# First mixing stage: a spare landing place for the fourth weight unit, a new order of splits, products dealt anew, and mean, centring and squares in halves

## The chip, the cores and the metric

The kernel runs on one core of a Trainium2 chip. The metric is the device time of one execution in microseconds (us); it is the median of several executions. TensorE (PE, with its weight loads as PEld), VectorE (DVE), ScalarE (ACT) and GpSimd (POOL) each work through a queue of their own in order; SyncE (SP) only issues transfers. The five meet at semaphores.

## The reference

Input `x` is 256 tokens by 1024 channels, all in float32. It passes one block of a first kind and two of a second. What the change touches is the mixing stage of the first block:

```
h = rms_norm(x, norm1_g); proj = h @ w_in            # 1024 -> 2560
q, k, v, u = split(proj)                              # 512, 512, 512, 2*512
attn = causal softmax attention, 8 heads of 64, after QK norm and rotary
a, g = halves of (u + glu_b);  h = a * sigmoid(g)
h = causal depthwise conv, 31 taps, 512 channels;  h = silu(layer_norm(h))
x = x + concat(attn, conv) @ w_out
```

After it come a gated feed-forward layer, then feed-forward layers and two other attention stages with their norms. The second block's `lam` is made of four 64-vectors (`even_lambda_2`) whose two products are summed during this first stage.

## The kernel before

**Weights in units.** Every weight matrix is cut into units of 128 x 2048 floats (1 MB). Unit n goes through four hands. SP loads it into one of three places of `raw` (`n % RAWS`). ACT copies it, rounded, to `w_hi` (`split_hi`, L473 in the line numbers of the profile). DVE subtracts to get `w_lo` (`split_lo`, L1892). PE multiplies with three products per tile: high by high, high by low, low by high. SP's load of unit n waits until DVE has split unit n-3 (`lo_done`), since that frees its place. Six places of `w_hi` and `w_lo` follow (`SLOTS`).

**The first stage.** Units 0 to 3 are the gated convolution's (g and a, twice two), 4 to 9 keys, queries and values, 10 to 13 the output projection. PE takes units 0 and 1 by `by_channels_first` and `by_channels_second`, 2 and 3 by `by_channels`, 4 to 9 by tiles of 128 tokens, two per unit, with attention work written out by hand between them (`mix_first` of the tensor block). PE writes unit 2 into the PSUM bank that unit 0 used, so it waits for ACT's `gate(0)`, the sigmoid of unit 0 (L697). DVE's `glu(1)` (L2215) multiplies by it and fills `hpad`, the padded input of the convolution.

**The convolution.** It is 4 groups of 128 channels by 31 taps. Group 1, and group 3's first 20 taps, are products on ACT (`taps`, L710, L714), which POOL adds (L1039 one group, L1042 two). ACT may be at most two products ahead of POOL. Group 0 and group 2's first 27 taps are multiply-adds on DVE (L2198, L2201), in the order of the list `DVE_TAPS`: 58 instructions, each waiting for the one before it on the same group. The rest are matmuls on PE (`conv`, L1783) with diagonal matrices that POOL builds (`build`, L1054). When all is summed (`side_ok`), PE forms the mean over channels (L1832), DVE subtracts it (L2309), ACT squares (L790), PE sums the squares (L1838), POOL takes the root (L980), PE spreads it (L1844), DVE scales (L2319), ACT applies silu (L797).

**Order on the engines.** No scheduler is at work: each engine's order is written out in its own `mix_first` (PE, ACT, DVE, POOL). `split_to(n)` means "split all units below n here". `mean_square(r)`, `rope_begin`, `rope_sum`, `rope_end` are the QK norm and rotary of one unit on DVE (L2225 to L2245); POOL's `root(r)` (L980) gives the norm's factor. `turned(u)` on PE (L1424) transposes the result. Before the stage, DVE's `setup()` waits for POOL's loads of the rotary table, the two norm gains and `lam_in` (`setup_in[1]`), sums the products of `lam_in` (L2559) and multiplies the tables (L2567); POOL's first `build` waits for that too.

Of the kernel before, what the change touches and what calls it, by code (L numbers as in the profile page):

```python
# [20 lines left out]
P = 128  # L21
# [42 lines left out]
def build(nc, a, out, phases):  # L64
    stack = ExitStack()
    with stack:
# [50 lines left out]
        lam_in, qk_g = wv(9472, 256), wv(9728, 2, 64)  # L117
# [120 lines left out]
        raw_in = [sem(f"raw_in{i}") for i in range(RAWS)]  # L238
        half_in = sem("half_in")
# [140 lines left out]

        def raw_view(n, w, by_rows=False):
            v = raw[:, n % RAWS, 0:KT * w]
            return v.rearrange("p (r n) -> p r n", r=2) if by_rows else v.rearrange("p (k n) -> p k n", k=KT)
# [35 lines left out]
        def _(sp):  # L419
            def load(n, src, width=UC, by_rows=False, turn=0):  # L420

                if n >= RAWS:
                    sp.wait_ge(lo_done, n - RAWS + 1 + SLOTS * turn)
                sp.dma_start(raw_view(n, width, by_rows), src).then_inc(raw_in[n % RAWS], 16)
# [32 lines left out]
        def _(act):  # L457
# [9 lines left out]
            def split_hi(n, width=UC, turn=0):  # L467

                act.wait_ge(raw_in[n % RAWS], 16 * (n // RAWS + 1) + turn * (16 * SLOTS // RAWS))
# [3 lines left out]
                nc.scalar.activation(w_hi[:, n % SLOTS, 0:w], raw[:, n % RAWS, 0:w], ACT.Copy).then_inc(hi_done, 1)  # L473
# [78 lines left out]
            def edge(ph):  # L552
                if ph["take"] == "input":
# [8 lines left out]
                    split_to(2)  # L562
                    act.wait_ge(params_T, 2)
# [123 lines left out]
            def mix_first(ph):  # L687
# [278 lines left out]
        def _(pool):  # L966
# [21 lines left out]
            pool.dma_start(lam_in, a["even_lambda_2"][0].rearrange("a b -> (a b)").partition_broadcast(P)).then_inc(setup_in[1], 16)  # L988
# [123 lines left out]
        def _(pe):  # L1112
# [620 lines left out]
            def mix_first(ph):  # L1733
# [133 lines left out]
        def _(dve):  # L1867
# [20 lines left out]
            def split_lo(n, width=UC, turn=0):  # L1888
# [3 lines left out]
                nc.vector.tensor_tensor(w_lo[:, n % SLOTS, 0:w], raw[:, n % RAWS, 0:w], w_hi[:, n % SLOTS, 0:w].bitcast(F32),  # L1892
# [7 lines left out]
            def split_pieces(n, pieces):  # L1900

                for i in pieces:
                    dve.wait_ge(hi_done, n + 1)
                    at = slice(i * UNIT // 4, (i + 1) * UNIT // 4)
                    ins = nc.vector.tensor_tensor(w_lo[:, n % SLOTS, at], raw[:, n % RAWS, at], w_hi[:, n % SLOTS, at].bitcast(F32), ALU.subtract)
# [277 lines left out]
            def mix_first(ph):  # L2183
# [5 lines left out]
                dve.wait_ge(setup_in[2], 16 * 2)  # L2189
# [109 lines left out]
                taps(5)  # L2299
                group_sums(L, 4)  # L2300
                taps(8)
# [326 lines left out]
```

## Time and profile before

| | |
|---|---|
| median of 3 runs | 1287.15 us (1286.68 to 1287.18) |
| profiled execution | 1286.3 us, span 1284.5 us |
| TensorE clock granted, mean | 0.998 |
| PE busy | 1275.7 us (99%) |
| DVE busy | 837.8 us (65%) |
| ACT busy | 676.7 us (53%) |
| POOL busy | 119.9 us (9%) |

A timeline row says when a group began, how long it took, on which engine and line, and in brackets how long the engine had sat idle before it and what released it. The stage that changes spans about the first 110 us. A matmul row's duration is longer than the distance to the next one, because matmuls overlap; on PE the distance between starts is what counts.

### The profile page before, as it was taken

How to read it: one execution, taken by the hardware profiler on the slowest of the kernel's cores; microseconds unless marked ns; L12 is line 12 of the kernel's file. 1: busy time of each engine (PE TensorE's matmuls, PEld its weight loads, DVE VectorE, ACT ScalarE, POOL GpSimd, SP SyncE). 2: the span in 40 equal slices, each digit the busy share in tenths (PEclk: the TensorE clock that was granted, in tenths of full speed). 3: DMA queues.
4: the chain of work that ended last, by engine and by line, in shares of the span. 5: the costliest groups of instructions: out<-in, count | busy, mean ns of one | idle time of the engine just before them, and what ended most of it. 6: DMA issues, size and time to landing. Idle time of an engine off the chain costs nothing.

```text
span 1284.5 us, 18324 instructions
## 1 busy us (share of the span) xinstructions
PE 1275.7 (99%) x7092; PEld 1091.4 (85%) x7092; DVE 837.8 (65%) x1102; ACT 676.7 (53%) x904; POOL 119.9 (9%) x135
## 2 busy tenths in 40 slices
PE   9999999999999999999999999999999999999998
PEld 8978888888888888887888888888888877888886
DVE  6997655565655548898765556655565776675552
ACT  6876554443544435656564444544454665564441
POOL 4860000000000000022000000000002120000000
PEclk9999999999999999999999999999999999999999
DMA  9526765563765553527565554675553755475530
GB/s 282 172 83 194 252 209 196 196 212 119 242 200 187 186 153 119 177 85 244 197 230 182 185 190 162 201 258 196 194 186 127 242 160 165 150 238 186 184 144 33
DMA packets 174352, 234.96 MB, mean 183 GB/s; under 512 B 4352, under 2 KB 154128, under 8 KB 174289
## 3 DMA queue, kind: packets, MB, share of 16 engines
q1 hardware_dynamic: 170368, 223.52, 52.9%
q0 software_dynamic: 3184, 9.37, 2.4%
q10 hardware_dynamic: 736, 1.19, 0.3%
q8 instruction: 43, 0.70, 0.2%
q14 instruction: 21, 0.16, 0.0%
HBM read 233.03 MB, written 1.05 MB: 182 GB/s over the span
## 4 chain that ended last, share of the span: by engine, by line
PE 93%; POOL 2%; DVE 2%; ACT 1%; issue 1%; DMA 0%; DVEq 0%; SPq 0%; POOLq 0%; ACTq 0%
PE psum L1225 23%; PE psum L1121 15%; PE psum L1122 14%; PE psum L1123 14%; PE psum L1233 12%; PE psum L1246 2%; PE psum L1188 2%; PE psum L1187 2%; PE psum L1186 2%; POOL ws L1042 2%; PE psum L1250 1%; PE psum L1457 1%; PE psum L1348 1%; PE psum L1505 1%; PE psum L1470 1%
## 5 line engine op out<-in xcount | busy, mean ns | idle before, releaser
L1892 DVE TENSOR_TENSOR w_lo<-raw,w_hi 128x2048 fp32r<-128x2048 f32 (+1 forms) x200 | 457.7, 2294 | 86.1 <-ACT w_hi L473 84.7
L473 ACT ACTIVATE w_hi<-raw 128x2048 fp32r<-128x2048 f32 (+1 forms) x212 | 403.5, 1907 | 35.5 <-PE psum L1123 13.7
L1225 PE MATMUL psum<-t_both,w_hi 128*128 128x512 f32 x1280 | 304.8, 390 | 0.0
L1225 PEld LDWEIGHTS psum<-t_both,w_hi 128*128 128x128 f32 x1280 | 237.4, 188 | 47.4
L1121 PE MATMUL psum<-w_hi,f_hi 128*128 128x512 f32 x488 | 192.8, 395 | 0.0
L1123 PE MATMUL psum<-w_hi,f_lo 128*128 128x512 f32 x488 | 190.2, 390 | 0.0
L1122 PE MATMUL psum<-w_lo,f_hi 128*128 128x512 f32 x488 | 190.1, 389 | 0.0
L1121 PE MATMUL psum<-w_hi,t_both 128*128 128x512 f32 (+2 forms) x464 | 165.8, 357 | 0.1
L1123 PE MATMUL psum<-w_hi,t_both 128*128 128x512 f32 (+2 forms) x464 | 162.4, 350 | 0.0
L1122 PE MATMUL psum<-w_lo,t_both 128*128 128x512 f32 (+2 forms) x464 | 162.2, 350 | 0.0
L1233 PEld LDWEIGHTS psum<-t_both,w_lo 128*128 128x128 f32 x1280 | 158.8, 192 | 3.1
L1233 PE MATMUL psum<-t_both,w_lo 128*128 128x256 f32 x1280 | 159.8, 283 | 0.0
L588 ACT ACTIVATE ws<-psum 128x512 f32<-128x512 f32 x40 | 23.9, 597 | 255.6 <-PE psum L1233 255.6
L2059 DVE TENSOR_TENSOR ws<-psum,ws 128x512 f32<-128x512 f32 x40 | 27.6, 691 | 195.5 <-ACT ws L588 195.5
L980 POOL TENSOR_TENSOR st<-st,minus_half 128x1 f32<-128x1 f32 (+3 forms) x35 | 31.2, 891 | 1074.5 <-DVE st L1939 764.0
L1123 PEld LDWEIGHTS psum<-w_hi,f_lo 128*128 128x128 f32 x488 | 91.6, 188 | 19.3
L1121 PEld LDWEIGHTS psum<-w_hi,f_hi 128*128 128x128 f32 x488 | 91.6, 188 | 18.6 <-issue 0.5
L1122 PEld LDWEIGHTS psum<-w_lo,f_hi 128*128 128x128 f32 x488 | 91.7, 188 | 18.1
L1121 PEld LDWEIGHTS psum<-w_hi,t_both 128*128 128x128 f32 x464 | 87.7, 189 | 14.9 <-issue 3.8
L1123 PEld LDWEIGHTS psum<-w_hi,t_both 128*128 128x128 f32 x464 | 87.7, 189 | 11.7
L1122 PEld LDWEIGHTS psum<-w_lo,t_both 128*128 128x128 f32 x464 | 87.8, 189 | 10.4
L684 ACT ACTIVATE ws<-ws,st 128x128 f32<-128x128 f32 x80 | 35.4, 444 | 19.1 <-DVE st L2162 19.1
(217 smaller groups left out, 1296.2 us busy)
## 6 DMA issues: line engine op xcount, KB each, us to landing
raw<-in_ffn_wg SPq DMA_DIRECT2D x44, 1024.0 KB, 5.6
raw<-in_ffn_wu SPq DMA_DIRECT2D x44, 1024.0 KB, 5.4
raw<-in_ffn_wd SPq DMA_DIRECT2D x44, 1024.0 KB, 5.1
raw<-in_even_w_in SPq DMA_DIRECT2D x12, 1024.0 KB, 5.3
raw<-in_odd_w_in SPq DMA_DIRECT2D x12, 1024.0 KB, 5.3
raw<-in_w_gate SPq DMA_DIRECT2D x11, 1024.0 KB, 5.5
raw<-in_w_up SPq DMA_DIRECT2D x11, 1024.0 KB, 5.4
raw<-in_w_down SPq DMA_DIRECT2D x11, 1024.0 KB, 5.0
```

Source lines behind the costliest of these rows:

```text
L473: nc.scalar.activation(w_hi[:, n % SLOTS, 0:w], raw[:, n % RAWS, 0:w], ACT.Copy).then_inc(hi_done, 1)
L684: nc.scalar.activation(p_buf[:, h % 2, lo:hi], s_buf[:, h % 2, lo:hi], ACT.Exp, scale=-1.0, bias=L["nmax"][:, c:c + 1], accum_out=L["sum"] ...
L980: nc.gpsimd.tensor_tensor(v, v, minus_half[:, 0:1].broadcast_to([P, v.shape[1]]), ALU.pow).then_inc(rstd_ready, 1)
L1042: nc.gpsimd.tensor_tensor(acc[:, 1::2, :], acc[:, 1::2, :], product[:, tap % 2, :, :], ALU.add)\
L1121: nc.tensor.matmul(o, lh, rh, start=start, stop=False)
L1122: nc.tensor.matmul(o, lh, rl, start=False, stop=False)
L1123: return nc.tensor.matmul(o, ll, rh, start=False, stop=stop)
L1186: nc.tensor.matmul(out, t_hi[:, k, ts], wh(k), start=k == 0, stop=False)
L1225: mm = nc.tensor.matmul(bank[b + c][:, :], wh[:, k, c * P:(c + 1) * P], t_both[:, k, :, :].rearrange("p a s -> p (a s)"), start=k == 0 and ...
L1233: mm = nc.tensor.matmul(bank[b + c][:, 0:S], wl[:, k, c * P:(c + 1) * P], t_hi[:, k, :], start=k == 0 and low_first, stop=k == KT - 1 and ...
L1892: nc.vector.tensor_tensor(w_lo[:, n % SLOTS, 0:w], raw[:, n % RAWS, 0:w], w_hi[:, n % SLOTS, 0:w].bitcast(F32), ALU.subtract).then_inc(lo_ ...
L2059: nc.vector.tensor_tensor(halves(f_s[:, b, :]), halves_of(4)[0], f_b[:, 0, :, :], ALU.add).then_inc(gate_sum, 1)
```

## The change

Five things are done. `raw_spare`, a region of the workspace `ws`, takes unit 3's raw weights, and SP issues that load as soon as the normalised input exists (`xn_ready`), before DVE has split unit 0; later units move up one place in `raw`, and from unit 7 on each waits for the same split as before. ACT and DVE split units in another order relative to their taps, the sigmoid table is loaded between units 1 and 2, and ACT's `gate(0)` stands behind unit 3's split. DVE's taps are dealt anew: 20 in front of `mean_square(0)` instead of 11, and 4 at the end instead of 13. The sums for `lam` leave `setup()` and stand between DVE's split of unit 6 and its taps. The mean is summed in another order with three waits, centring and squaring go in two halves, and the sum of squares goes to bank 5.

```diff
+        raw_spare = wv(6008, UNIT)
-        lam_in, qk_g = wv(9472, 256), wv(9728, 2, 64)
+        lam_in, qk_g = wv(8400, 256), wv(9728, 2, 64)
+        SPARE = RAWS
+        def raw_of(n):
+            return raw_spare if n == SPARE else raw[:, (n - (n > SPARE)) % RAWS, :]
+        def raw_landed(n):
+            m = n - (n > SPARE)
+            return (spare_in, 16) if n == SPARE else (raw_in[m % RAWS], 16 * (m // RAWS + 1))
...
-        DVE_TAPS = [(tap, 0) for tap in range(11)]
-        for n in (3, 2, 5, 3, 2, 2, 9, 5, 3, 5, 8):
-            for i in range(n):
-                ct = 0 if i % 2 else 2
-                DVE_TAPS.append((sum(c == ct for _, c in DVE_TAPS), ct))
+        DVE_TAPS = []
+        for ct in map(int, "0000000000000" "2020202" "202" "20" "20202" "202" "20" "20" "202020202" "20202" "202" "2022"):
+            DVE_TAPS.append((sum(c == ct for _, c in DVE_TAPS), ct))
...  SP, load(n)
-                if n >= RAWS:
-                    sp.wait_ge(lo_done, n - RAWS + 1 + SLOTS * turn)
+                if n == SPARE:
+                    sp.wait_ge(xn_ready, 2 * T)
+                elif n > SPARE:
+                    sp.wait_ge(lo_done, n - RAWS + (n > 2 * RAWS) + SLOTS * turn)
...  ACT, input edge
                     split_to(2)
+                    nc.scalar.activation(st[:, 150:151], st[:, 2:3], ACT.Sigmoid)
+                    split_to(3)
                     act.wait_ge(params_T, 2)
...  ACT, mix_first
-                split_to(3)
+                split_to(4)
                 gate(0)
-                split_to(4)
-                taps(2)
                 split_to(5)
-                taps(2)
+                taps(4)
+                split_to(6)
                 gate(2)
                 taps(2)
-                split_to(6)
-                taps(2)
                 split_to(7)
-                taps(3)
+                taps(5)
                 square(4)
...
-                act.wait_ge(cen_ok, 1)
-                nc.scalar.activation(V["sq"], V["acc"], ACT.Square).then_inc(sq4_ok, 1)
-                act.wait_ge(sq4_ok, 1)
+                for g in range(2):
+                    act.wait_ge(cen_ok, g + 1)
+                    cts = slice(2 * g, 2 * g + 2)
+                    nc.scalar.activation(V["sq"][:, cts, :], V["acc"][:, cts, :], ACT.Square).then_inc(sq4_ok, 1)
+                act.wait_ge(sq4_ok, 2)
...  PE, mix_first
-                pe.wait_ge(conv_ok, 2)
-                pe.wait_ge(side_ok, 1)
-                for ct in range(4):
-                    mm = nc.tensor.matmul(bank[4][:, 0:S], mean_w[:, :], V["acc"][:, ct, :], start=ct == 0, stop=ct == 3)
+                for ct in (1, 0, 2, 3):
+                    if ct == 1:
+                        pe.wait_ge(tap_added, TAPS - 1)
+                    elif ct == 0:
+                        pe.wait_ge(conv_ok, 1)
+                    elif ct == 2:
+                        pe.wait_ge(side_ok, 1)
+                    mm = nc.tensor.matmul(bank[4][:, 0:S], mean_w[:, :], V["acc"][:, ct, :], start=ct == 1, stop=ct == 3)
                 mm.then_inc(mean_ok, 1)
                 rows(0, 1)
-                pe.wait_ge(sq4_ok, 1)
                 for t in range(T):
                     for ct in range(4):
-                        mm = nc.tensor.matmul(bank[4][:, S + t:S + t + 1], V["sq"][:, ct, t * P:(t + 1) * P], mean_w[:, 0:1],
+                        if t == 0 and ct % 2 == 0:
+                            pe.wait_ge(sq4_ok, ct // 2 + 1)
+                        mm = nc.tensor.matmul(bank[5][:, S + t:S + t + 1], V["sq"][:, ct, t * P:(t + 1) * P], mean_w[:, 0:1],
...  DVE, mix_first; the sums for lam leave setup()
-                dve.wait_ge(setup_in[2], 16 * 2)
+                def lam_sums():
+                    dve.wait_ge(setup_in[2], 16 * 3)
+                    (the two products of lam_in, then lam_sum)
...
+                split_to(4)
                 glu(1)
-                split_to(4)
-                taps(2)
                 split_to(5)
-                taps(9)
+                taps(7)
                 split_to(6)
+                taps(6)
                 glu(3)
                 split_to(7)
+                lam_sums()
+                taps(7)
                 mean_square(0)
...
                 group_lo(0, 6)
-                taps(5)
+                taps(4)
                 group_sums(L, 4)
-                taps(8)
...
-                nc.vector.tensor_tensor(V["acc"], V["acc"], bank[4][:, 0:S].unsqueeze(1).broadcast_to([P, 4, S]), ALU.subtract)\
-                    .then_inc(cen_ok, 1)
+                for g in range(2):
+                    cts = slice(2 * g, 2 * g + 2)
+                    nc.vector.tensor_tensor(V["acc"][:, cts, :], V["acc"][:, cts, :], bank[4][:, 0:S].unsqueeze(1).broadcast_to([P, 2, S]), ALU.subtract)\
+                        .then_inc(cen_ok, 1)
...
             def setup():
                 dve.wait_ge(ident_in, 16)
-                dve.wait_ge(setup_in[1], 16 * 4)
+                dve.wait_ge(setup_in[1], 16 * 3)
```

## Rows read from the trace of the kernel before

**Rows 1.** The profile's page: busy time by engine.

```profile
PE 1275.7 (99%) x7092; PEld 1091.4 (85%) x7092; DVE 837.8 (65%) x1102; ACT 676.7 (53%) x904; POOL 119.9 (9%) x135
```

**Rows 2.** Who waited for whom, PE: engine, operation, releaser: us, times, longest.

```profile
PE psum L1505 <- ACT ws L666: 0.6, 1, 0.6
```

**Rows 3.** Timeline of PE: start, us, engine, line, operation.

```profile
23.59 0.28 PE L1121 MATMUL psum<-t_both,w_hi 128*128 128x256 f32 x1
...
59.94 0.38 PE L1121 MATMUL psum<-w_hi,t_both 128*128 128x256 f32 x1
...
62.92 0.29 PE L1424 MATMUL psum<-ident,g_pre 128*128 128x128 f32 x1
...
98.47 0.39 PE L1123 MATMUL psum<-w_hi,f_lo 128*128 128x512 f32 x1
99.07 0.27 PE L1838 MATMUL psum<-mean_w,g_row 128*128 128x1 f32 x1 [0.21 <-ACT g_row L790]
```

**Rows 4.** Timeline of DVE, 15 to 29 us.

```profile
15.94 2.29 DVE L1892 TENSOR_TENSOR w_lo<-raw,w_hi 128x2048 fp32r<-128x2048 f32 x1 [1.02 <-ACT w_hi L473]
19.18 0.22 DVE L2559 CUSTOM_DVE_ANT_0 ws<-ws 128x64 f32<-128x64 f32 x1 [0.95 <-DMA ws<-in_even_lambda]
...
19.48 1.03 DVE L2567 SCALAR_TENSOR_TENSOR qk_rope<-rope,ws 128x128 f32<-128x128 f32 x6
...
23.99 0.88 DVE L2215 SCALAR_TENSOR_TENSOR ws<-psum,p_col,ws 128x256 f32<-128x256 f32 x2 [1.02 <-PE psum L1174]
26.11 2.29 DVE L1892 TENSOR_TENSOR w_lo<-raw,w_hi 128x2048 fp32r<-128x2048 f32 x1 [1.24 <-ACT w_hi L473]
```

**Rows 5.** Timeline of DVE, 31 to 66 us.

```profile
31.49 4.68 DVE L2201 SCALAR_TENSOR_TENSOR psum<-ws,tap_col,psum 128x256 f32<-128x256 f32 x9
...
45.61 1.16 DVE L2245 TENSOR_TENSOR g_pre<-g_row,st 128x512 f32<-128x512 f32 x1 [0.43 <-POOL st L980]
46.69 3.38 DVE L1892 TENSOR_TENSOR w_lo<-raw,w_hi 128x2048 fp32r<-128x2048 f32 x1
...
57.15 2.29 DVE L1892 TENSOR_TENSOR w_lo<-raw,w_hi 128x2048 fp32r<-128x2048 f32 x1
...
61.54 1.21 DVE L2245 TENSOR_TENSOR g_pre<-g_row,st 128x512 f32<-128x512 f32 x1
...
63.35 2.05 DVE L2201 SCALAR_TENSOR_TENSOR psum<-ws,tap_col,psum 128x256 f32<-128x256 f32 x5
```

**Rows 6.** DVE by form, 24 to 94 us: the splits, busy us and mean ns.

```profile
L1892 DVE TENSOR_TENSOR w_lo<-raw,w_hi 128x2048 fp32r<-128x2048 f32 x8 | 20.3, 2532 | 1.3 <-ACT w_hi L473 1.2
```

**Rows 7.** Timeline of ACT.

```profile
18.42 1.92 ACT L473 ACTIVATE w_hi<-raw 128x2048 fp32r<-128x2048 f32 x1
20.35 1.28 ACT L697 ACT_TABLE_LOAD   x1
21.65 0.84 ACT L697 ACTIVATE ws<-psum,p_col 128x256 f32<-128x256 f32 x2
24.09 1.92 ACT L473 ACTIVATE w_hi<-raw 128x2048 fp32r<-128x2048 f32 x1 [1.60 <-DMA raw<-in_w_in]
...
97.97 1.05 ACT L790 ACTIVATE g_row<-ws 128x1024 f32<-128x1024 f32 x1
```

**Rows 8.** Timeline of POOL.

```profile
20.69 4.07 POOL L1054 TENSOR_TENSOR ws<-ident,tap_col 128x512 f32<-128x512 f32 x2 [5.87 <-DVE qk_rope L2567]
26.98 2.03 POOL L1039 TENSOR_TENSOR ws<-ws 128x256 f32<-128x256 f32 x1 [2.22 <-ACT ws L714]
...
45.49 0.73 POOL L1039 TENSOR_TENSOR ws<-ws 128x256 f32<-128x256 f32 x1
```

**Rows 9.** Transfers issued at 3.1 us (unit 1) and 15.0 us (unit 3): KB, us to landing.

```profile
raw<-in_w_in SPq DMA_DIRECT2D x1, 1024.0 KB, 10.9
...
raw<-in_w_in SPq DMA_DIRECT2D x1, 1024.0 KB, 9.1
```

**Rows 10.** All transfers of `raw`, 0 to 60 us.

```profile
DMA to landing us min/median/max: 4.8/7.0/13.9
```

More of the change, by code:

```diff
@@ L238, in build @@
         raw_in = [sem(f"raw_in{i}") for i in range(RAWS)]
+        spare_in = sem("spare_in")
         half_in = sem("half_in")
@@ L379, in row_src @@
             return w[bass.ds(r0, UC), :].rearrange("(r p) n -> p r n", p=P)
+        SPARE = RAWS
[4 more added lines that the diff above has]
+            return (spare_in, 16) if n == SPARE else (raw_in[m % RAWS], 16 * (m // RAWS + 1))
         def raw_view(n, w, by_rows=False):
-            v = raw[:, n % RAWS, 0:KT * w]
+            v = raw_of(n)[:, 0:KT * w]
             return v.rearrange("p (r n) -> p r n", r=2) if by_rows else v.rearrange("p (k n) -> p k n", k=KT)
@@ L420, in load @@
             def load(n, src, width=UC, by_rows=False, turn=0):
[L422 to L424 removed]
+                if n == SPARE:
+                    sp.wait_ge(xn_ready, 2 * T)
+                elif n > SPARE:
+                    sp.wait_ge(lo_done, n - RAWS + (n > 2 * RAWS) + SLOTS * turn)
+                sp.dma_start(raw_view(n, width, by_rows), src).then_inc(raw_landed(n)[0], 16)
             for t in range(T):
@@ L467, in split_hi @@
             def split_hi(n, width=UC, turn=0):
-                act.wait_ge(raw_in[n % RAWS], 16 * (n // RAWS + 1) + turn * (16 * SLOTS // RAWS))
+                landed, count = raw_landed(n)
+                act.wait_ge(landed, count + turn * (16 * SLOTS // RAWS))
                 if n >= SLOTS:
@@ L472, in split_hi @@
                 w = KT * width
-                nc.scalar.activation(w_hi[:, n % SLOTS, 0:w], raw[:, n % RAWS, 0:w], ACT.Copy).then_inc(hi_done, 1)
+                nc.scalar.activation(w_hi[:, n % SLOTS, 0:w], raw_of(n)[:, 0:w], ACT.Copy).then_inc(hi_done, 1)
             def split_to(n):
@@ L987, in _ @@
                 pool.dma_start(qk_g[:, i, :], a[name][0, :].partition_broadcast(P)).then_inc(setup_in[1], 16)
-            pool.dma_start(lam_in, a["even_lambda_2"][0].rearrange("a b -> (a b)").partition_broadcast(P)).then_inc(setup_in[1], 16)
+            pool.dma_start(lam_in, a["even_lambda_2"][0].rearrange("a b -> (a b)").partition_broadcast(P)).then_inc(setup_in[2], 16)
             pool.dma_start(masks[:, :], a["mask_tab"]).then_inc(setup_in[2], 16)
@@ L1891, in split_lo @@
                 w = KT * width
-                nc.vector.tensor_tensor(w_lo[:, n % SLOTS, 0:w], raw[:, n % RAWS, 0:w], w_hi[:, n % SLOTS, 0:w].bitcast(F32),
+                nc.vector.tensor_tensor(w_lo[:, n % SLOTS, 0:w], raw_of(n)[:, 0:w], w_hi[:, n % SLOTS, 0:w].bitcast(F32),
                                         ALU.subtract).then_inc(lo_done, 1)
@@ L1904, in split_pieces @@
                     at = slice(i * UNIT // 4, (i + 1) * UNIT // 4)
-                    ins = nc.vector.tensor_tensor(w_lo[:, n % SLOTS, at], raw[:, n % RAWS, at], w_hi[:, n % SLOTS, at].bitcast(F32), ALU.subtract)
+                    ins = nc.vector.tensor_tensor(w_lo[:, n % SLOTS, at], raw_of(n)[:, at], w_hi[:, n % SLOTS, at].bitcast(F32), ALU.subtract)
                 if i == 3:
@@ L2188, in mix_first @@
                 roots = seen[id(rstd_ready)]
-                dve.wait_ge(setup_in[2], 16 * 2)
+                def lam_sums():
+                    dve.wait_ge(setup_in[2], 16 * 3)
+                    for i in range(2):
+                        ins = nc.vector.tensor_tensor_reduce(out=lam_in[:, 128 * i:128 * i + 64], in0=lam_in[:, 128 * i:128 * i + 64],
+                                                             in1=lam_in[:, 128 * i + 64:128 * i + 128], scale=1.0, scalar=0.0,
+                                                             op0=ALU.mult, op1=ALU.add, accum_out=st[:, 20 + i:21 + i])
+                    ins.then_inc(lam_sum, 1)
                 def taps(n):
@@ L2313, in mix_first @@
                 dve.wait_ge(var_ok, 1)
-                nc.vector.tensor_scalar(st[:, 10:12], bank[4][:, S:S + T], EPS, None, ALU.add).then_inc(ms_ready, 1)
+                nc.vector.tensor_scalar(st[:, 10:12], bank[5][:, S:S + T], EPS, None, ALU.add).then_inc(ms_ready, 1)
                 nx(rstd_ready, 5)
                 dve.wait_ge(spread_ok, 1)
-                dve.wait_ge(cen_ok, 1)
+                dve.wait_ge(cen_ok, 2)
                 for g in range(2):
@@ L2555, in setup @@
                 dve.wait_ge(ident_in, 16)
-                dve.wait_ge(setup_in[1], 16 * 4)
-                for i in range(2):
-                    ins = nc.vector.tensor_tensor_reduce(out=f_s[:, i, 0:64], in0=lam_in[:, 128 * i:128 * i + 64],
-                                                         in1=lam_in[:, 128 * i + 64:128 * i + 128], scale=1.0, scalar=0.0,
-                                                         op0=ALU.mult, op1=ALU.add, accum_out=st[:, 20 + i:21 + i])
-                ins.then_inc(lam_sum, 1)
+                dve.wait_ge(setup_in[1], 16 * 3)
                 for i in range(2):
```

## The prediction

> **What bounds the kernel now.** I read the page first: PE is busy 99% of the span [rows 1], so only what makes PE wait, or gives it less to multiply, can move the time, and this change leaves the number of matmuls as it is. Next come the waits of PE: in the stage that changes the longest is 0.6 us [rows 2], and the timeline adds 0.21 us in front of the sum of squares [rows 3]. With two or three smaller hesitations I count about 1.2 us that any change of this stage could recover. Third, the timeline of DVE. From 26.11 us on DVE runs without a pause longer than 0.43 us [rows 5] until the convolution is summed, while before 26.11 it is idle four times: 1.02, 0.95, 1.02 and 1.24 us [rows 4]. So DVE is full where it matters, and PE is only just behind it at two places. Unit 8's split ends at 57.15 + 2.29 = 59.44 [rows 5] and PE takes that unit at 59.94 [rows 3]: 0.5 us to spare. The rotary of unit 6 ends at 61.54 + 1.21 = 62.75 [rows 5] and PE turns it at 62.92 [rows 3]: 0.17 us to spare. This last figure is what the change is measured against.
>
> **The early load.** Unit 3's load moves from 14.95 us to the moment the normalised input exists, about 9.9 us, and does not wait for unit 0's split. Before, it took 9.1 us to land, and ACT sat waiting for it until 24.09 [rows 7, 9]. What it takes when issued at 9.9, behind units 1 and 2, no row shows. Bounds: 9.1 us [rows 9] gives 19.0; the slowest of all, 13.9 us [rows 10], gives 23.8. I take 10.9 us, the value of unit 1, which was also issued behind a full queue [rows 9]: landed at 20.8. POOL's six small setup loads are in flight at the same time and could push it either way. The Trainium skill's page "DMA: Bandwidth & Descriptors", section "Queues, rings and completion order", says that each DMA engine takes turns between queues packet by packet; that rule speaks against the change, since unit 3 then shares its engines with the setup loads, and by it the landing lies nearer the upper bound. The 9.1 us for a megabyte, issued into an almost empty queue, is on its side.
>
> **ACT.** The split of unit 2 started at 18.42 without waiting for data [rows 7]. The sigmoid table load, 1.28 us [rows 7], moves in front of it into a pause ACT has anyway, and costs nothing. Now unit 3's split, 1.92 us, and only then `gate(0)`, 0.84 us [rows 7], follow: 20.8 + 1.85 + 0.84 = 23.5. PE starts unit 2 at 23.59 [rows 3] and needs that gate. Before, the gate was done at 22.5. So a wait with 1.1 us to spare becomes one with 0.1, and every microsecond by which unit 3 lands after 20.8 is one on PE. At the lower bound this is nothing, at the upper 3.0 us. I take 0.
>
> **DVE, the start.** Unit 1's split ends at 18.23. The tables, 1.03 us, no longer wait for `lam_in`, which came at 19.18 [rows 4], and unit 2's split ends at about 21.7; the padding's memset lies under nothing but costs 0.15. Unit 3's split could begin at 21.8. But POOL's two builds become free to run at the same moment. Before, they were queued up at 20.69 behind the split of unit 2 and took 4.07 us together [rows 8], about 1.0 each once DVE was out of the way; then DVE was idle, now it wants to go on. I take one build in between: unit 3's split begins at 22.9, which is also what the landing at 20.8 gives (ACT done at 22.7). Against 26.11 before [rows 4] that is 3.2 us earlier. Bounds: 21.8, and 25.8 with the landing at 23.8.
>
> **DVE, what is added ahead of unit 8.** Nine taps are moved up in front of `mean_square(0)`: the single chain on group 0 grows by two at 4.68/9 = 0.52 us, and seven alternate between groups at 2.05/5 = 0.41 us [rows 5]: 3.9 us. `glu(1)`, 0.88 us, used to lie in front of unit 3's split and now lies behind [rows 4]. The sums for `lam` bring 0.30 us (from 19.18 to 19.48 [rows 4]). The pause of 0.43 us goes [rows 5], since POOL is no longer busy with its tenth addition when the root is wanted. Sum: 3.9 + 0.9 + 0.3 - 0.4 = 4.7 us.
>
> **Collisions with POOL.** A split takes 2.29 us alone, but 3.38 at 46.69 [rows 5], and the eight from 24 to 94 us take 20.3 us [rows 6], 2.0 more than 8 x 2.29; POOL's addition that began at 26.98, inside a split, took 2.03 instead of 0.73 [rows 4, 8]. So one waits until the other's instruction is through, and all 2.0 us fall between units 5 and 7. Walking both queues by these durations I find 1.7 us in the new order; bounds 0 and 3. The Trainium skill, page "SBUF — State Buffer", section "Who interferes with whom", states this: a DVE instruction with two SBUF inputs and a GpSimd one that reads SBUF exclude each other for the whole instruction, and the first to issue decides. The trace agrees with it. By that rule the taps, whose accumulator is in PSUM, don't collide.
>
> **Sum at unit 8.** DVE is later by 4.7 - 3.2 - 0.3 = 1.2 us. Less the 0.17 to spare at the rotary of unit 6: PE is 1.0 us later from there. DVE's queue is then the same instructions in the same order until its last taps, POOL's additions hang on the same roots, so both stay about 1.2 us late and PE keeps its distance; the 0.6 us wait [rows 2] stays.
>
> **The end.** DVE has nine taps less in its last stretch, 3.6 us. It earns nothing: PE reached the mean with no wait listed, and it is its own matmuls that end last there. The same holds for the mean's new order. Centring in halves costs DVE some 0.05 us more and lets ACT begin earlier, but ACT comes from unit 12's split, at 97.97 [rows 7], so squaring does not start earlier; its first half ends after half of 1.05 us, and PE's 0.21 us [rows 3] goes: -0.2. The bound from the starts in rows 3 is 0.60 us between two matmuls, which can't all be pause. The other end is nothing, if the second half is then waited for. The bank of the sum of squares costs nothing.
>
> **Sum.** 1.0 - 0.2 = +0.8 us on the profiled execution's 1286.3, 1287.1. The median of the runs is 0.85 above it, so I expect **1287.9 us** against 1287.15. A measurement of this kernel can tell 0.2%, 2.6 us, from no change; this is within it.
>
> **Rivals.** *It meets unit 8 in time.* DVE starts unit 3 at 21.8 and meets POOL less often (0 to 1 us of collisions): 4.7 - 4.3 - 1.5 = 1.1 us early. Then PE loses nothing and some of the 1.2 us of waits go, 0.2 to 1.2: 1286.0 to 1287.0. For it: four pauses before 26.11. Against: POOL's queue is as full as DVE's. Chance 0.25.
>
> *The late delay is swallowed.* PE is 1.0 late at unit 8, but POOL and ACT are not; they were up to 2 us ahead at POOL's tenth addition. Then the waits of 0.6 and those around it are gone, since PE comes later: 1.0 - 0.2 - 0.8 = 0: 1287.0 to 1287.4. For it: PE's waits at the end are for ACT. Against: POOL's roots wait for DVE. Chance 0.2.
>
> *Slower: unit 3 lands late and `gate(0)` stands behind it.* Place: PE's unit 2. It decides from a landing at 20.8 on. At 22.5 PE waits 1.7 us there, unit 3's split begins at 24.4 instead of 22.9, so DVE is 2.7 late at unit 8 and PE 2.5 in all (the two don't add, the later rules): +2.3, 1289.5; at 23.8 it is +3.5, 1290.7. For it: the slowest landing, and the setup loads in flight. Against: the queue had free time when unit 3 was issued before. By the page's turn-taking rule above this is the case that comes about. Chance 0.17.
>
> *Nothing changes where it counts*, within 0.2 us of before: a special case of the second, and in it.
>
> The forecast itself, 1287.4 to 1288.7, has 0.38. From these: within 0.2% 0.85; slower by more than 2.6 us (over 1289.7) 0.12, most of the slower rival's upper half and what I have not seen; faster by as much (under 1284.6) 0.03, since no wait of that size is there to remove. Range for 8 in 10: 1286.0, the first rival's lower end, to 1289.7.
>
> **What would show it.** Right: ACT's split of unit 3 begins near 20.8; the matmul row of unit 2 stays at 23.6; DVE's first tap row precedes 29; the split of unit 8 ends near 60.6 and PE starts that unit about 0.7 late; the rotary of unit 6 ends near 63.9; ACT's squares are two rows and PE's wait for them is gone; after 107 us every PE row is shifted by one constant. Wrong: PE waiting for ACT L697 at unit 2 (slower rival); DVE ahead at unit 8 (first rival); a changed distance after 110 us, for which I have no reason.

## The result and the profile after

The changed kernel takes 1288.95 us in the median of 22 runs (1287.83 to 1290.0), the kernel before 1287.09 us in 22 runs beside it (1285.63 to 1289.1). The ratio is 1.0014, with a 95% interval of 1.0009 to 1.002. That is 1.9 us slower, less than the 0.2% that I called no change, but its interval leaves out 1. The forecast was 1287.9 and the range went to 1289.7. The number held, but the way there was that of the slower rival.

The profiled execution takes 1288.94 us, with a span of 1287.1 and a granted clock of 0.998; before, 1286.3 and 1284.5. The profiles are 2.6 us apart and the medians 1.9: the changed kernel's profile lies at its median, the one of before 0.8 us below its own. A profile is one execution, and a start can differ: in four of the fourteen profiles of this document, none of them of these two kernels, PE's first weight product starts at 13.3 us, in the others at 10.9 to 11.9. One of the four, `halves_only` below, which has the waits of before, is 2.09 us late at unit 2 and still 1.1 at the end of the stage. So I read places from the profiles and sizes of whole kernels from the medians.

The page, busy time of each engine, is that of [rows 1] within 2.2 us for each:

```profile
PE 1275.9 (99%) x7092; PEld 1091.5 (85%) x7092; DVE 837.3 (65%) x1103; ACT 677.2 (53%) x906; POOL 117.7 (9%) x135
```

Nothing was added to any engine, so the time is in waits. These are PE's waits in the first 118 us (engine, tile, line waited for; us in total, times, longest), against the one of 0.6 us in [rows 2]:

```profile
PE psum L1136 <- issue: 1.9, 1, 1.9
...
PE psum L1136 <- DVE g_row L2156: 0.7, 1, 0.7
...
PE psum L1520 <- ACT ws L682: 0.6, 1, 0.6
```

Two are new, the first two. The timeline of PE (start, us, engine, line, operation, in brackets the idle time before it) puts them at units 2 and 7, and shows the rotary of unit 6, the last weight product ahead of the sum of squares, and that sum:

```profile
25.56 0.36 PE L1136 MATMUL psum<-t_both,w_hi 128*128 128x256 f32 x1 [1.95 <-issue]
...
55.70 0.39 PE L1136 MATMUL psum<-w_hi,t_both 128*128 128x256 f32 x1 [0.69 <-DVE g_row L2156]
...
66.03 0.30 PE L1439 MATMUL psum<-ident,g_pre 128*128 128x128 f32 x1
...
101.59 0.39 PE L1138 MATMUL psum<-w_hi,f_lo 128*128 128x512 f32 x1
101.82 0.22 PE L1858 MATMUL psum<-mean_w,g_row 128*128 128x1 f32 x1
```

Against [rows 3]: unit 2 is 1.97 us late (25.56 for 23.59), the rotary of unit 6 is 3.11 us late (66.03 for 62.92), the sum of squares 2.75 (101.82 for 99.07). From PE's first transposes after the stage on, which come at 119.83 for 117.09, nothing more happens: the rest of the span is 1167.3 us after and 1167.4 before. The whole difference lies in this stage, and it has three steps: +1.97, +1.1, -0.4.

The first step is told by ACT. Its timeline from the split of unit 2 on, against [rows 7]:

```profile
17.12 1.91 ACT L487 ACTIVATE w_hi<-raw 128x2048 fp32r<-128x2048 f32 x1 [0.64 <-DMA raw<-in_w_in]
...
22.82 1.91 ACT L487 ACTIVATE w_hi<-ws 128x2048 fp32r<-128x2048 f32 x1 [3.55 <-DMA ws<-in_w_in]
24.64 0.82 ACT L713 ACTIVATE ws<-psum,p_col 128x256 f32<-128x256 f32 x2
```

ACT sits for 3.55 us waiting for unit 3's raw weights, splits them, and only then does the gate. That ends at 25.46, and PE starts unit 2 at 25.56. The wait is listed with no releaser ("issue"); the row that ends 0.1 us before it names the cause, and with the gate moved forward the wait is gone (`gate_first_third`, below). The load itself, in the view of the DMA issues (KB, then us from issue to landing), against [rows 9]:

```profile
ws<-in_w_in SPq DMA_DIRECT2D x1, 1024.0 KB, 12.9
```

The second step is told by DVE, against [rows 4, 5]:

```profile
19.13 2.29 DVE L1912 TENSOR_TENSOR w_lo<-raw,w_hi 128x2048 fp32r<-128x2048 f32 x1 [0.88 <-ACT w_hi L487]
...
24.86 2.29 DVE L1912 TENSOR_TENSOR w_lo<-ws,w_hi 128x2048 fp32r<-128x2048 f32 x1 [3.31 <-ACT w_hi L487]
27.07 0.87 DVE L2243 SCALAR_TENSOR_TENSOR ws<-psum,p_col,ws 128x256 f32<-128x256 f32 x2
...
55.24 0.41 DVE L2156 TENSOR_TENSOR g_row<-psum,qk_rope 128x256 f32<-128x256 f32 x1
...
60.28 2.29 DVE L1912 TENSOR_TENSOR w_lo<-raw,w_hi 128x2048 fp32r<-128x2048 f32 x1
...
98.06 0.70 DVE L2392 TENSOR_TENSOR psum<-psum,ws 128x512 f32<-128x512 f32 x1 [4.71 <-ACT ws L692]
```

Unit 2's split is early, as foreseen. Unit 3's starts at 24.86, only 1.25 us before the 26.11 of [rows 4]. From there to unit 8's split DVE needs 60.28 - 24.86 = 35.42 us where it needed 57.15 - 26.11 = 31.04. So 4.4 us are put in and 1.25 gained: 3.1 us late, and PE is 3.1 us late behind it. The place where PE feels it is the third product of unit 5's rotary (L2156), which ends at 55.65; it frees the bank that unit 7 writes, and PE writes it from 55.70 on. The last row shows the other end: with nine taps fewer ahead of it DVE is idle for 4.71 us there, against 1.19 in the kernel before.

### The profile page after: what moved, and what is told of

It reads as the page before. It is cut to its first block, busy times and chain, and to the rows that moved or that the text cites. A ratio compares the mean times of both kernels' runs of the same rounds, so it can differ in the third digit from the quotient of the medians.

```text
span 1287.1 us, 18335 instructions
## 1 busy us (share of the span) xinstructions
PE 1275.9 (99%) x7092; PEld 1091.5 (85%) x7092; DVE 837.3 (65%) x1103; ACT 677.2 (53%) x906; POOL 117.7 (9%) x135
## 3 DMA queue, kind: packets, MB, share of 16 engines
q10 hardware_dynamic: 736, 1.19, 0.3%
## 4 chain that ended last, share of the span: by engine, by line
PE 91%; POOL 3%; DVE 2%; DMA 1%; issue 1%; ACT 1%; DVEq 0%; SPq 0%; POOLq 0%; ACTq 0%
PE psum L1240 23%; PE psum L1136 14%; PE psum L1137 14%; PE psum L1138 14%; PE psum L1248 12%; PE psum L1261 2%; POOL ws L1057 2%; PE psum L1203 2%; PE psum L1202 2%; PE psum L1201 2%; PE psum L1265 1%; DMA ws<-in_w_in 1%; PE psum L1472 1%; PE psum L1363 1%; PE psum L1520 1%
## 5 line engine op out<-in xcount | busy, mean ns | idle before, releaser
L1912 DVE TENSOR_TENSOR w_lo<-raw,w_hi 128x2048 fp32r<-128x2048 f32 x199 | 454.5, 2290 | 85.5 <-ACT w_hi L487 84.1
L487 ACT ACTIVATE w_hi<-raw 128x2048 fp32r<-128x2048 f32 x211 | 401.5, 1907 | 35.1 <-PE psum L1138 13.7
```

The source lines that it names most:

```text
L487: nc.scalar.activation(w_hi[:, n % SLOTS, 0:w], raw_of(n)[:, 0:w], ACT.Copy).then_inc(hi_done, 1)
L1912: nc.vector.tensor_tensor(w_lo[:, n % SLOTS, 0:w], raw_of(n)[:, 0:w], w_hi[:, n % SLOTS, 0:w].bitcast(F32), ALU.subtract).then_inc(lo_done, 1)
```

## Experiments

The theory, A: one late transfer works in two ways that don't add. It holds the gate behind it (2.0 us on PE at unit 2), and it lets DVE begin unit 3 only 1.2 us earlier while 4.4 us of work have been put in front of unit 8 (3.1 us on PE at unit 7). Taking away one of the two leaves most of the loss. Its rivals: B, the gate alone is the cause; C, the new deal on DVE alone is.

### First group: undo one part at a time

The gate back in front of unit 3's split (`gate_first`), against B:

```diff
-                split_to(4)
                 gate(0)
+                split_to(4)
```

> The changed kernel with one edit: ACT does gate(0) before it splits unit 3, instead of after. Theory A (one late transfer, two ways): unit 3 lands at about 22.8 us; it holds PE once through gate(0), 2.0 us at unit 2, and once through DVE, whose split of unit 3 ends at 27.1 with 4.7 us of work moved in front, so that DVE is 3.1 us late at unit 8 and PE meets that. The two don't add. Then PE's wait of 1.95 us at unit 2 goes, but waits of the same sum appear between 45 and 63 us, and the time stays at 1288.8 (within 0.3 of the changed kernel). Theory B (the gate is the loss, and the later 0.7 us wait a thing of its own): 1.95 us come back, 1287.0. Theory C (the dealing of the taps alone is the loss, and the gate's wait hides under it): as A, 1288.8.

Measured: 1288.09 us beside 1286.89 for the kernel before; ratio 1.0013, 1.0004 to 1.0022. The gain of the gate alone isn't there, which speaks against B. But the profile shows less than it should: in it PE's first weight product began at 13.35 us, and PE had no wait for DVE in it at all. It was run twice more, below.

DVE's order and deal of taps as before, all the rest of the change kept (`old_dve`), against C. `lam_sums` stays where the change put it, ahead of `mean_square(0)`, and the mean waits for group 0 as before:

```diff
-        for ct in map(int, "0000000000000" "2020202" "202" ...):
+        DVE_TAPS = [(tap, 0) for tap in range(11)]
+        for n in (3, 2, 5, 3, 2, 2, 9, 5, 3, 5, 8):
...
-                split_to(4)
                 glu(1)
+                split_to(4)
+                taps(2)
                 split_to(5)
-                taps(7)
+                taps(9)
...
```

> The changed kernel with DVE's order and its taps as before (11 taps ahead of mean_square(0), 13 at the end); the early load, ACT's order and the halves stay. Theory A: PE still waits 2.0 us for gate(0) at unit 2, but DVE is then only 0 to 0.5 us late against before, so no further wait follows: +2.0 - 0.35 = +1.6 us on before, 1288.7. Theory B: the same 1288.7. Theory C: the loss is gone, 1287.0 or less.

Measured: 1287.28 us; ratio 1.0006, 0.9997 to 1.0015. PE's waits in the stage, and two rows:

```profile
PE psum L1138 <- issue: 2.4, 1, 2.4
...
PE psum L1522 <- ACT ws L684: 0.4, 1, 0.4
```
```profile
26.08 0.36 PE L1138 MATMUL psum<-t_both,w_hi 128*128 128x256 f32 x1 [2.43 <-issue]
...
58.91 2.29 DVE L1914 TENSOR_TENSOR w_lo<-raw,w_hi 128x2048 fp32r<-128x2048 f32 x1
```

No wait for DVE is left, the one at unit 2 is. The first transposes after the stage come at 118.70, 1.6 us after the 117.09 of before: with the old deal the late gate alone costs that much in the profile. C falls as the whole cause. The median, though, missed the 1288.7 of A and B by 1.4 us and lies nearer to C's 1287.0; set against both undone (next run), which shares the halves and the early load, it is 2.05 us, the wait's size. Here the late delay is partly swallowed, as one of my rivals had it: PE is 2.49 us late at unit 2 and 1.93 at the mean.

Both undone (`gate_old_dve`): the two edits above together.

> Both edits: gate(0) ahead of unit 3's split, and DVE's order and taps as before. What is left of the change is the early load and the halves at the end. Theory A: neither way is open, PE does not wait at unit 2 nor at unit 8; DVE's split of unit 3 begins at about 24.9 instead of 26.1, and with the halves' 0.35 us the time is 0.3 to 1.0 us under before, 1286.1 to 1286.8. Theory B: the same. Theory C: the same. A rival of all three (the ring's new places or the later sums for lam cost something by themselves): 1287.5 or more.

Measured: 1285.23 us; ratio 0.9989, 0.998 to 0.9998; lower than the forecast of 1286.1 or more. This is the changed kernel less its two costs, and its median is below that of the kernel before:

```profile
PE psum L1522 <- ACT ws L684: 0.6, 1, 0.6
```
```profile
24.61 2.29 DVE L1914 TENSOR_TENSOR w_lo<-ws,w_hi 128x2048 fp32r<-128x2048 f32 x1
...
56.44 2.29 DVE L1914 TENSOR_TENSOR w_lo<-raw,w_hi 128x2048 fp32r<-128x2048 f32 x1
...
62.65 0.27 PE L1441 MATMUL psum<-ident,g_pre 128*128 128x128 f32 x1
```

The first is PE's only wait of note, the one of [rows 2]. Unit 8's split starts at 56.44 against 57.15 in [rows 5]. PE is 0.27 us early at unit 2 and at the rotary of unit 6, 0.72 at the mean, 1.09 at the sum of squares. Of the 0.45 us between rotary and mean 0.16 and 0.27 are won at two of PE's transposes L1470 (at 66.72 and 82.58 us in the kernel before, the second listed there as a wait for ACT's L684).

Only the halves at the end, on the kernel before (`halves_only`):

```diff
+                for g in range(2):
+                    act.wait_ge(cen_ok, g + 1)
+                    cts = slice(2 * g, 2 * g + 2)
+                    nc.scalar.activation(V["sq"][:, cts, :], V["acc"][:, cts, :], ACT.Square).then_inc(sq4_ok, 1)
```

> The kernel before with only the end of the change: mean in the new order (group 0 waits for both groups here, since the old dealing ends group 2 first), centring and squares in halves, the sum of squares in bank 5. The halves are worth the pause ahead of L1838: 0.2 to 0.4 us, 1286.7 to 1286.9, and the distance from PE's last conv matmul to 110 us is shorter by that much. Rival (the pause returns later, at the root or at t_lo): no difference, 1287.1.

Measured: 1285.6 us; ratio 0.9992, 0.9983 to 1.0001, alone not told from none. In the timeline PE's sum of squares follows the mean by 4.58 us. The kernel before has 4.95, from this row to the 99.07 of [rows 3]:

```profile
94.12 1.99 PE L1832 MATMUL psum<-ws,mean_w 128*128 128x256 f32 x8
```

The 4.58 us stand in the changed kernel too (97.24 to 101.82), and every kernel with the halves has 4.57 to 4.60. So this part gives 0.37 us wherever it stands.

The median is 1.3 us lower, below the forecast of 1286.7 and more than the trace explains. The single executions tell why such a gain is to be read with care. Of the 33 of the kernel before that stand beside this group's runs 11 took 1285.3 to 1285.8 us, 16 took 1286.6 to 1287.4 with a mean granted clock of 0.996 or 0.997, and 6 took 1289.0 to 1289.2. Of `halves_only` 9 of 11 took 1285.1 to 1285.9, of `gate_old_dve` 8 of 11 took 1285.0 to 1285.8. The lowest groups are 0 and 0.3 us apart; the rest of the 1.3 and 1.7 us is that the median of before falls into its middle group. What makes that group isn't shown, since the one profile of the kernel before (1286.3, clock 0.998) is in none of the three.

### Second group: the deal's price, and what holds the load

The changed kernel once more (`after_again`), as it is.

> The changed kernel unchanged, so that it stands beside the kernel before and the next three on one chip. Expected 1.6 to 2.2 us over the kernel before. Where PE's first weight product starts near 13.3 us instead of 11.3 (the two starts seen so far), its wait at unit 2 should be nearly gone, since ACT and DVE don't start later, and the whole should still end within 0.5 us of the other start.

Measured: 1288.82 us beside 1287.01, 1.8 more, as forecast; ratio 1.0011, 1.0002 to 1.002. PE's first weight product came at 10.99. The load took 13.3 us, the wait at unit 2 was 2.26, and something new came behind it, told in the last section.

What the forecast says of a start at 13.3, that ACT and DVE don't start later with it, is not so: in `gate_first` ACT's split of unit 1 begins at 15.10 where the changed kernel has 13.04, and unit 3's load is issued at 11.29 instead of 9.83.

The kernel `gate_first` again (`gate_first_again`).

> gate(0) ahead of unit 3's split again; its profile had PE starting 2.0 us late, at 13.35, so it could not tell. All theories: about 1288.1. Theory A, if this profile has the start at 11.3: no PE wait at unit 2, and waits that sum to 2.3 to 2.8 us for DVE between 40 and 63 us. Theory B: no such waits beyond 0.9 us.

Measured: 1288.74 us; ratio 1.0013, 1.0004 to 1.0022. PE began at 13.34 once more; one wait, 0.44 us, for DVE's L2156, so again no clear profile, but again a loss, 1.7 us over the kernel before after 1.2 in the first run.

The deal without the early load (`deal_only`): unit 3 goes back into the ring of three places, and the gate stands in front. DVE's new order and taps stay:

```diff
-            return raw_spare if n == SPARE else raw[:, (n - (n > SPARE)) % RAWS, :]
+            return raw[:, n % RAWS, :]
...
-                if n == SPARE:
-                    sp.wait_ge(xn_ready, 2 * T)
-                elif n > SPARE:
-                    sp.wait_ge(lo_done, n - RAWS + (n > 2 * RAWS) + SLOTS * turn)
+                if n >= RAWS:
+                    sp.wait_ge(lo_done, n - RAWS + 1 + SLOTS * turn)
```

> The changed kernel without the early load (unit 3 waits for unit 0's split and goes to the ring, as before) and with gate(0) ahead of unit 3's split: what DVE's new order costs when nothing comes earlier. By the prediction's sum, 4.7 us of DVE work stand ahead of unit 8: unit 3's split begins at 26.1, unit 8's at 61.3 to 61.9, PE has 3.9 to 4.3 us of waits by 63 us, less 0.35 for the halves: 1290.6 to 1291.2. Theory B (the deal costs nothing, only the gate): 1286.7.

Measured: 1289.68 us; ratio 1.002, 1.0011 to 1.0029: 2.7 us slower, where I had written 3.6 or more.

```profile
PE psum L1133 <- DVE g_row L2153: 2.1, 1, 2.1
```
```profile
26.02 2.29 DVE L1909 TENSOR_TENSOR w_lo<-raw,w_hi 128x2048 fp32r<-128x2048 f32 x1 [4.99 <-ACT w_hi L484]
...
61.42 2.29 DVE L1909 TENSOR_TENSOR w_lo<-raw,w_hi 128x2048 fp32r<-128x2048 f32 x1
```

The first pair measures the term by itself: 61.42 - 26.02 = 35.40 us from unit 3's split to unit 8's, within 0.02 of the 35.42 of the changed kernel. The new order costs DVE 4.4 us there, whatever the load does. The profile's end of the stage is 3.95 us late, close to the forecast; the median's difference is 2.7. Of the 1.3 between them 0.7 is that the profile of before lies below its median, 0.6 that this kernel's profile, 1290.24, lies above its own. The profile has one wait, of 2.1 us, and behind it a fall of the clock on which PE loses another 1.5 (last section). That fall need not have added to the time: DVE ends unit 6's rotary at 67.03, 4.3 us later than before, and PE turns it at 67.18, so without the fall PE would have waited for DVE instead.

Is it the six small setup loads that hold unit 3's? In `late_loads` the three that nobody needs early wait for it:

```diff
+            pool.wait_ge(spare_in, 16)
             pool.dma_start(lam_in, a["even_lambda_2"] ...
```

> The changed kernel, but POOL issues the loads of lam_in, masks and subln (448 KB) only when unit 3 has landed. If they are what holds unit 3 up, it lands 1.0 to 1.5 us sooner than 22.8, and PE and DVE gain that: 1287.5 to 1288.0 where the changed kernel has 1289.0. Rival (unit 3 lands when its turn in SP's queue comes, whatever POOL loads): 22.8 as before and the same time.

Measured: 1288.08 us; ratio 1.0008, 0.9999 to 1.0017.

```profile
ws<-in_w_in SPq DMA_DIRECT2D x1, 1024.0 KB, 10.1
```
```profile
20.00 1.92 ACT L487 ACTIVATE w_hi<-ws 128x2048 fp32r<-128x2048 f32 x1 [0.86 <-DMA ws<-in_w_in]
```
```profile
22.04 3.98 DVE L1913 TENSOR_TENSOR w_lo<-ws,w_hi 128x2048 fp32r<-128x2048 f32 x1 [0.61 <-ACT w_hi L487]
...
59.15 2.29 DVE L1913 TENSOR_TENSOR w_lo<-raw,w_hi 128x2048 fp32r<-128x2048 f32 x1
```
```profile
21.80 2.07 POOL L1070 TENSOR_TENSOR ws<-ident,tap_col 128x512 f32<-128x512 f32 x2
```
```profile
PE psum L1137 <- DVE g_row L2157: 1.5, 2, 1.2
```

The load lands in 10.1 us instead of 12.9. The other profiles with all setup loads in place and this load issued at 9.6 to 10.4 us have 11.9, 11.9, 13.3, 13.4 and 13.4, so the three loads that now wait had held it for 1.8 to 3.3 us, more than I had forecast and more than their bytes (448 KB at the 352 GB/s moved from 20 to 25 us in the changed kernel would be an estimated 1.3 us). The median is 0.7 us under that of `after_again`, less than either interval. Unit 3's high half is ready at 21.9 and PE doesn't wait at unit 2. But the prediction's place for DVE is not reached even now: the split starts at 22.04 and takes 3.98 us, beside POOL's two builds, so it ends at 26.02, where 22.9 + 2.29 would have been 25.2. Unit 8's split comes at 59.15, 2.0 late, and PE waits 1.5 us for DVE. With the load on time the 4.4 us still don't fit.

### Third group: settle B, and look for the best

`gate_first` a third time (`gate_first_third`), since it had no profile that starts early.

> gate(0) ahead of unit 3's split, a third time, for a profile in which PE starts its first weight product at 11.3 us. Theory A: no wait at unit 2; DVE's splits of units 3 and 8 start near 24.9 and 60.3 as in the changed kernel; PE has one or two waits for DVE's rotary (L2156) that sum to 2.3 to 2.9 us before the rotary of unit 6 is turned near 65.9; total 1288.1 to 1288.8. Theory B: no waits, unit 6's rotary turned near 64.0, total 1287.0.

Measured: 1288.52 us beside 1286.98; ratio 1.0011, 1.0002 to 1.002. PE began at 11.90. ACT does the gate in its idle time, at 20.60, and waits for the load behind it:

```profile
20.60 0.84 ACT L713 ACTIVATE ws<-psum,p_col 128x256 f32<-128x256 f32 x2
22.37 1.92 ACT L487 ACTIVATE w_hi<-ws 128x2048 fp32r<-128x2048 f32 x1 [0.93 <-DMA ws<-in_w_in]
```
```profile
PE psum L1136 <- DVE g_row L2156: 2.6, 2, 1.4
```
```profile
24.05 0.28 PE L1136 MATMUL psum<-t_both,w_hi 128*128 128x256 f32 x1
...
48.64 0.39 PE L1136 MATMUL psum<-w_hi,t_both 128*128 128x256 f32 x1 [1.40 <-DVE g_row L2156]
...
56.25 0.39 PE L1136 MATMUL psum<-w_hi,t_both 128*128 128x256 f32 x1 [1.16 <-DVE g_row L2156]
...
66.58 0.30 PE L1439 MATMUL psum<-ident,g_pre 128*128 128x128 f32 x1
```

Here A is seen whole, though in the slowest of this kernel's eleven executions (1289.73). PE takes unit 2 without a wait at 24.05, 1.5 us before the changed kernel, loses that again in two waits for DVE, and turns unit 6's rotary at 66.58, no earlier than the 66.03 of the changed kernel. B falls.

The version with both undone, again (`gate_old_again`).

> gate(0) first and DVE's old order, again, on another chip: 1.0 to 1.8 us under the kernel before, as in the first job (1285.23 against 1286.89). If the first job's chip made it, 0.3 or less.

Measured: 1286.08 us; ratio 0.9991, 0.9982 to 1.0; 0.9 us under the kernel before, just short of the forecast. PE had one wait more than in the first profile:

```profile
43.72 0.69 DVE L2255 TENSOR_REDUCE st<-ws 128x8 f32<-128x512 f32 x1 [1.70 <-ACT ws L741]
```
```profile
PE psum L1138 <- DVE g_row L2158: 0.8, 1, 0.8
```

ACT's square of unit 4 stands behind two of its taps, ACT may be only two ahead of POOL, and POOL's additions met DVE's splits otherwise than in the first profile. The square came at 43.11 instead of 40.80, DVE waited 1.70 us for it, and PE 0.8 for DVE. What this order gives depends on where those meetings fall.

The same with the setup loads late as well (`gate_old_late`).

> gate(0) first, DVE's old order, and POOL's loads of lam_in, masks and subln behind unit 3. Unit 3 lands at about 20.0 instead of 21.7, DVE is further ahead, but PE has no wait for DVE left to lose, so theory A gives the same time as gate_old_again within 0.3 us; the wait for ACT of 0.55 us ahead of L1522 stays. A rival: DVE meets POOL's two builds, as it did in the run with late loads (a split of 3.98 us), which changes nothing either unless it holds glu(1) past 29: then 0.5 us more.

Measured: 1285.66 us; ratio 0.9991, 0.9982 to 1.0. The load took 9.8 us, but with the gate and the old deal nobody waits for it: DVE waits 3.13 us for PE's product, does `glu`, and starts unit 3 at 25.50. The median is 0.4 us under `gate_old_again`, which the intervals don't tell from none. PE's only wait of note was the 0.6 us one.

That one is for keeping the attention's exponentials, which begin once DVE has the row maxima. So the maxima go ahead of three taps (`maxima_first`, otherwise `gate_old_late`):

```diff
-                taps(3)
                 rooted_maxima(6)
                 rooted_maxima(7)
+                taps(3)
```

> As gate_old_late, and DVE does the maxima of heads 6 and 7 ahead of the three taps that stood there. What is left of PE's waits is 0.55 us for head 5's transposed weights on ACT (L1522), which hang behind the exponentials of head 6. These can start 0.2 to 0.4 us sooner (the scores of head 6 are only there at 84.5), so 0.2 to 0.4 us less: 1284.9 to 1285.1 where the kernel before has 1286.9. Rival (ACT's own taps are what comes last): nothing.

Measured: 1285.4 us beside 1286.98; ratio 0.9987, 0.9978 to 0.9996.

```profile
PE psum L1523 <- ACT ws L684: 0.2, 1, 0.2
```

The wait fell from 0.57 to 0.24 us, but not by the edit alone: this profile starts at 13.34, and `halves_only`, which starts so without the edit, has 0.4 there. The forecast of 1285.1 or less was missed by 0.3. This kernel and `gate_old_dve` have lower medians than both kernels, by 1.6 and 1.7 us against the one before. Each is little more than its interval, `gate_old_dve` run again gave 0.9, and most of it is the middle group of the kernel before, told under `halves_only`. What a trace shows is the 1.09 us of `gate_old_dve` against the one profile of the kernel before.

**The four beside each other.** The early load and the halves are in all four; they differ in the gate and in DVE's order. Medians over the kernel before beside them: both undone -1.7 and -0.9 us; the late gate alone (`old_dve`) +0.4; DVE's new order alone (`gate_first`, three times) +1.2, +1.7 and +1.5; both +1.9 and +1.8. From the -1.7 of `gate_old_dve` the gate costs 2.05 alone, the order 2.86 alone, and both 3.5 instead of 4.9. Each has an interval of some 1.2 us either way, so by themselves the medians only lean towards A; the waits in the traces carry it.

## Why the prediction's range held and its mechanism did not

The range held because it took in the slower rival. The forecast's own path did not come about: it gave +0.8 us on the profile, and the profile has +2.6. That the median came within 1.1 us of 1287.9 is in part luck, since the medians differ by 0.8 us less than the profiles.

**The landing of unit 3: the step that failed.** I took 10.9 us, that of unit 1, from bounds of 9.1 and 13.9, and put the landing at 20.8. It took 12.9 and 13.3 us in the two profiles of the changed kernel, which puts it at 22.8 in the first; ACT's row begins at 22.82. Both are inside the bounds and near the upper. `late_loads` and `gate_old_late` show what held it: 10.1 and 9.8 us once three of the six setup loads are out of the way, against 11.9 to 13.4 with all of them at the same issue time. So my 10.9 was nearly right for a queue without them. I had named them and given them no term. The rule in the Trainium skill, page "DMA: Bandwidth & Descriptors", section "Queues, rings and completion order", that each DMA engine takes turns between queues, had spoken for the upper bound; these profiles agree with it in direction, by 1.8 us at the least.

**The gate: 0 taken, 1.95 us measured.** The formula was right: "every microsecond by which unit 3 lands after 20.8 is one on PE". A landing at 22.8 makes 2.0.

**DVE's start of unit 3: 22.9 taken, 24.86 measured.** This is the same error once more, 22.8 + 1.9 and the hand-over. POOL's builds, which I thought the other limit, did not meet the split at all there. They do when the load is early (3.98 us for one split in `late_loads`), and my one build in between was 0.8 us too little for that case. Unit 3's load is the one late event behind both this and the gate.

**What is put in ahead of unit 8: 4.7 less 0.3, measured 4.4.** Two kernels give 35.42 and 35.40 against 31.04. By the starts of DVE's rows the taps bring 3.84 us (3.9 taken), `glu(1)` 0.91 (0.9 taken), and the pause of 0.4 goes as taken. The sums for `lam` bring 0.83, where I took 0.30, and the splits of the stretch give back 0.76, where I took 0.3. So the exact sum is luck: two errors of 0.5 cancel. The first instruction of the sums takes 0.75 us instead of its 0.22 of [rows 4], with POOL's additions running from 34.41 to 43.82; all twelve profiles with the sums in this place have 0.75 to 0.77:

```profile
42.27 0.75 DVE L2214 CUSTOM_DVE_ANT_0 ws<-ws 128x64 f32<-128x64 f32 x1
```

I had walked the splits past POOL's additions and left out this instruction, which also has its inputs in SBUF. The eight splits from 24 to 94 us cost 1.2 us more than 8 x 2.29 where they had cost 2.0 [rows 6]:

```profile
L1912 DVE TENSOR_TENSOR w_lo<-raw,w_hi 128x2048 fp32r<-128x2048 f32 x7 | 17.2, 2457 | 0.1
...
L1912 DVE TENSOR_TENSOR w_lo<-ws,w_hi 128x2048 fp32r<-128x2048 f32 x1 | 2.3, 2293 | 3.3 <-ACT w_hi L487 3.3
```

I had foreseen 1.7.

**Where PE meets DVE.** First not at the rotary of unit 6 with 0.17 us to spare, but one unit earlier; unit 6's rotary, which ends at 65.88 with PE at 66.03, adds only the last 0.1 us. The third product of unit 5's rotary ended at 52.51 in the kernel before and PE wrote the freed bank at 52.81, so 0.3 us were to spare. I had compared only splits and rotaries with the matmuls that read them, and missed that a read also frees a bank. It cost little here, since the whole of DVE is shifted: 3.1 late on DVE, 3.1 on PE.

**The two don't add.** The slower rival had this, and with the measured landing its own rule gives 1.2 + 2.0 - 0.2 = 3.0 at the rotary of unit 6; measured 3.11. It gave 1289.5 for a landing at 22.5, and the median is 1288.95. By its rule the profile's end would be 2.8 late; it is 2.74. So the rival I gave 0.17 was the case. Its figure for a landing at 23.8 was added up 0.2 us too low: 25.8 instead of 26.11 and 4.4 put in make 4.1 on DVE, and by its own rule +3.7, not +3.5.

**The end: -0.2 taken, -0.37 measured**, and 0.35 to 0.38 in all thirteen profiles that have the halves. The second half of the squares is ready in time too. The nine taps earn nothing, as forecast, and after the stage every row is shifted by one constant, as forecast. The 0.6 us wait stays, as forecast.

**What stays open.** Why PE begins at 11.3 or 13.3 us in the same kernel. The place is known: four matmuls ahead of it, here in the changed kernel and in `gate_first`, take twice as long.

```profile
5.44 1.98 PE L1332 MATMUL psum<-ws 1*128 1x512 f32 x4
```
```profile
6.04 3.78 PE L1332 MATMUL psum<-ws 1*128 1x512 f32 x4
```

Also open is what puts half of the kernel before's executions 1.5 us above its fastest.

## What to carry to other kernels

An earlier load is worth what its landing allows, not its issue: count every transfer in flight, small ones of other queues too, and where its landing has bounds 5 us apart, put nothing behind it in an in-order queue that another engine waits for; what needs only data already there goes in front. Time gained at one place is best not spent in advance: the new order put 4.4 us of work where 1.2 had been gained, and took the taps from where PE did not wait for them. And when one late event works along two paths, undo both before judging either.

## What the runs showed of the hardware

After PE had waited 2.26 us its granted clock fell to 0.52, the 1.2 GHz level of the two, for some 3 us. In `after_again`, by stretches (window, length, PE busy and count, granted clock, DMA share, GB/s), and the matmul rows, whose starts are 0.21 us apart where at full clock they are 0.12:

```profile
24.00:26.00 2.00, 0.00 (x0) 1.00 1.10 347
26.00:29.00 3.00, 2.93 (x14) 0.52 1.02 326
29.00:30.00 1.00, 1.00 (x8) 0.74 0.32 114
30.00:32.00 2.00, 2.00 (x19) 1.00 0.13 25
```
```profile
26.81 0.41 PE L1136 MATMUL psum<-t_both,w_hi 128*128 128x256 f32 x1
27.02 0.41 PE L1137 MATMUL psum<-t_both,w_hi 128*128 128x256 f32 x1
```

From unit 2's start to the next rotary PE needed 27.49 us (26.07 to 53.56) against 25.98 in the other profile of the same kernel (25.56 to 51.54): another 1.5 us lost. Not all of it stays: the other profile waits 0.69 us for DVE at unit 7 and this one doesn't, and the ends of the stage are only 0.6 us apart. `deal_only` shows it after its wait of 2.1 us, with 0.53 from 50 to 53:

```profile
50.00:53.00 3.00, 3.00 (x17) 0.53 0.02 5
```

It doesn't follow each wait of that length: `old_dve` waited 2.43 us and the changed kernel 1.95 without it. So the two waits of 2.26 and 2.1 us in this stage had 1.5 us on top, and the other two had nothing; what kept the clock up there isn't shown.

The granted clock of the first 13 us doesn't fit the rows in every profile: in the four that start at 13.3 us it reads 1.00 from 7 to 13 us, while the sixteen transposes ahead of the first weight product take 3.7 us, no less than the 3.5 us that they take in the kernel before, where it reads 0.50 to 0.71.

A DVE split that meets two of POOL's builds takes 3.98 us instead of 2.29, the dearest meeting seen in this case; before, the worst was 3.38 [rows 5]. A small instruction can meet too: the 0.22 us one of the `lam` sums takes 0.75.
